# Two-block transformer: output tiles worked in pairs, more identity products, earlier small loads, one modulation chunk moved ahead

**Trace summary.** One profiled execution on the slowest core, in us unless ns is written; L12 is line 12 of the kernel. 1 busy time (PEld: TensorE's weight loads), 2 busy tenths in 40 slices (PEclk: granted clock), 3 DMA queues, 4 the chain that ended last, 5 costly groups with the idle time before them and its releaser, 6 DMA issues.

```text
span 3151.2 us, 32483 instructions
## 1 busy us (share of the span) xinstructions
PE 2928.3 (93%) x12980; PEld 1703.9 (54%) x12980; DVE 983.1 (31%) x1968; ACT 550.3 (17%) x1059; POOL 96.3 (3%) x169
## 2 busy tenths in 40 slices
PE   7999889988889998998998899999999999999998
PEld 3455534333335463433333686674884676674883
DVE  2545432312315453121111344343100434343001
ACT  1143311111111341111010113220000213310000
POOL 2100000000001000000000000001000000000000
PEclk9998889999999998999898999999999999999999
DMA  9413139999997345999999442224344332315342
GB/s 275 142 36 141 54 120 374 409 410 409 410 408 250 112 158 196 397 409 410 409 410 404 129 141 81 81 81 162 134 140 167 134 134 81 107 62 174 139 139 75
DMA packets 237361, 669.79 MB, mean 213 GB/s; under 512 B 8064, under 2 KB 18616, under 8 KB 237248
## 3 DMA queue, kind: packets, MB, share of 16 engines
q1 hardware_dynamic: 230432, 653.28, 55.1%
q0 software_dynamic: 6816, 14.94, 2.1%
HBM read 667.09 MB, written 2.90 MB: 213 GB/s over the span
## 4 chain that ended last, share of the span: by engine, by line
PE 73%; DMA 17%; DVE 5%; ACT 2%; issue 1%; SPq 1%; POOL 1%; DVEq 0%; ACTq 0%; POOLq 0%
PE bank L778 32%; DMA ring<-in_exp_w_up_dram 16%; PE bank L791 10%; PE bank L1342 8%; PE bank L1360 5%; PE bank L1001 3%; PE bank L306 2%; PE bank L1192 2%; PE bank L1137 1%; PE bank L1053 1%; PE bank L933 1%; SPq L511 1%; PE bank L832 1%; PE bank L1163 1%; PE bank L955 1%
## 5 line engine op out<-in xcount | busy, mean ns | idle before, releaser
L791 PE MATMUL bank<-ring,arena 128*64 128x512 f32 (+1 forms) x3072 | 712.6, 620 | 81.3 <-DMA ring<-in_exp_w_up_dram 46.7
L778 PE MATMUL bank<-arena,ring 128*128 128x256 f32 (+1 forms) x2496 | 531.5, 375 | 0.6 <-ACT arena L406 0.6
L791 PEld LDWEIGHTS bank<-ring,arena 128*64 128x64 f32 (+1 forms) x3072 | 215.7, 127 | 555.8 <-issue 477.2
L778 PEld LDWEIGHTS bank<-arena,ring 128*128 128x128 f32 x2496 | 465.3, 191 | 67.1 <-ACT arena L406 1.1
L778 PE MATMUL bank<-ring,arena 128*128 128x512 f32 (+1 forms) x1116 | 470.6, 582 | 3.2 <-DVE arena L2756 2.0
L778 PEld LDWEIGHTS bank<-ring,arena 128*128 128x128 f32 x1116 | 211.6, 191 | 251.9 <-issue 246.9
L1342 PE MATMUL bank<-ring,arena 128*128 128x512 f32 x640 | 295.5, 593 | 0.0
L1360 PEld LDWEIGHTS bank<-ring 128*128 128x128 f32 x1248 | 154.0, 192 | 42.0 <-issue 37.3
L2445 DVE COPY arena<-bank 128x512 f32<-128x512 f32 (+1 forms) x64 | 44.0, 688 | 424.5 <-PE bank L791 424.5
L306 PE MATMUL bank<-arena 128*128 128x128 f32 (+5 forms) x608 | 87.8, 291 | 86.2 <-DVE arena L2273 17.2
L1342 PEld LDWEIGHTS bank<-ring,arena 128*128 128x128 f32 x640 | 112.0, 191 | 92.8 <-issue 92.8
(11 more groups left out here) (298 smaller groups left out, 2286.8 us busy)
## 6 DMA issues: line engine op xcount, KB each, us to landing
ring<-in_exp_w_gate_dram SPq DMA_DIRECT2D x64, 2048.0 KB, 23.6
ring<-in_exp_w_up_dram SPq DMA_DIRECT2D x64, 2048.0 KB, 23.8
ring<-in_exp_w_down_dram SPq DMA_DIRECT2D x64, 2048.0 KB, 20.3
ring<-in_w_in_dram SPq DMA_DIRECT2D x42, 2048.0 KB, 7.7
ring<-in_ada_w_dram SPq DMA_DIRECT2D x24, 2048.0 KB, 12.3
ring<-in_w_ffn_up_dram SPq DMA_DIRECT2D x20, 2048.0 KB, 7.8
ring<-in_w_out_dram SPq DMA_DIRECT2D x8, 2048.0 KB, 10.0
ring<-in_w_ffn_down_dram SPq DMA_DIRECT2D x8, 2048.0 KB, 7.7
```

The lines of the kernel that those rows point to most:

```text
L778: last = mm(o, lhs(k), rhs(k), start=start and k == 0, stop=stop and k == kt - 1)
L791: last = mm(U(us[c])[g * rows:(g + 1) * rows, :], lhs(k), rhs(i, c), start=(k < 2), stop=(k >= KT - 2))
```

**Starting point.**

| | before |
|---|---|
| median of 3 runs | 3156.96 us (3151.11 to 3157.49) |
| the profiled execution | 3153.11 us |
| its span in the trace | 3151.2 us |
| mean granted TensorE clock | 0.961 |
| TensorE products busy | 2928.3 us (93%) |
| TensorE weight loads busy | 1703.9 us (54%) |
| VectorE busy | 983.1 us (31%) |
| ScalarE busy | 550.3 us (17%) |
| GpSimd busy | 96.3 us (3%) |

**Task.**

```python
def reference(x, c, ctx, ...):
    x = first_block(x, c, ctx, c_ctx, ada_w, ada_b, norm1_g, norm2_g, w_in, w_out, head_out_g, ...)
    return second_block(x, w_in_2, b_igate_2, b_fgate_2, g_mlstm_norm_2, conv_w_2, a_log_2, ...)

def _layer(x, w_in, b_igate, b_fgate, g_mlstm_norm, conv_w, a_log, dt_bias, g_gdn_norm, ...):
    proj = jnp.einsum('bsd,dn->bsn', x, w_in)
    qa, ka, va, oa, ia, fa, qkv_b, zb, beta_b, a_b, gate_a, gate_b = jnp.split(proj, SPLIT_POINTS, axis=-1)
    ...
```

**Patch.** Four parts. (1) In layer 0, output tiles 0 and 1, and then 2 and 3, are worked in turn, step by step; the table puts the fill ahead of them into 37 entries instead of 31 and leaves three later entries without a fill step, so that 26 steps (one pair) stand in the attention and the other pair behind it. Layer 1 keeps its tiles one by one. (2) Twelve identity products more ahead of the first attention scores, and ahead of the wait for `rank_ready` in the route. (3) Nine small loads of the second block are issued by GpSimd ahead of the expert loop of the first block's last layer; the gate weights have a semaphore of their own, which is waited for later. (4) The first modulation chunk of layer 1 is multiplied, and its rows copied, ahead of the last scatter of layer 0; in layer 1 two more modulation steps stand ahead of the norm.

```diff
@@ fill_table
-            until = 31 if l < DEPTH - 1 else 19
+            until = 37 if l < DEPTH - 1 else 19
...
+            else:
+                for i in (9, 18, 27):
+                    rest[i] = 0
             return table + rest
+
+        def output(l, out_tile):
+
+            if l == DEPTH - 1:
+                for t in tiles(l):
+                    yield from out_tile(t)
+                return
+            for t in (0, 2):
+                other = out_tile(t + 1)
+                for step in out_tile(t):
+                    yield
+                    next(other, None)
+                    yield
+                next(other, None)
@@ GpSimd, ahead of the expert loop
+                if l == DEPTH - 1:
+                    get(CAUSAL, A["c_causal_t"], "smalls2")
+                    get(PICK[:, 0:15], A["c_pick"], "smalls2")
+                    get_rows_2(0)
@@ GpSimd, second block (get_rows_2: the seven loads of rows and biases)
             for l in range(DEPTH):
+                if l:
+                    get_rows_2(l)
                 if l == 0:
-                    get(CAUSAL, A["c_causal_t"], "smalls2")
-                    get(STRICT, A["c_strict_t"], "smalls2")
-                    get(m2["levels"], A["c_levels"], "smalls2")
-                    get(PICK[:, 0:15], A["c_pick"], "smalls2")
+                    get(STRICT, A["c_strict_t"], "gates2")
+                    get(m2["levels"], A["c_levels"], "gates2")
...
                 for at, first, n in ((0, W2_BETA, 8), (32, W2_I, 4), (64, W2_F, 4), (96, W2_A, 8)):
-                    get(WG[:, :, at:at + n], ..., "smalls2")
+                    get(WG[:, :, at:at + n], ..., "gates2")
@@ TensorE
+        def keep_busy(n_products, lane):
+
+            u = bank_for(lane)
+            for i in range(n_products):
+                mm(U(u)[:, 0:P], ident[:, :], ident[:, :], start=True, stop=True)
+            return u
...
+            def begin(l):
+
+                nc.tensor.wait_ge(sem["rows_in"], pe.due("rows_in", 16 * (9 if l == 0 else 7)))
+                chunks[0] = 0
+                u = bank_for()
+                turn(U(u)[:, 0:92], ROWS[0:92, :]).then_inc(full[u % BANKS], 1)
+                if l == 0:
+                    nc.tensor.wait_ge(sem["silu_c"], pe.due("silu_c"))
+                for step in modulation(l, 0):
+                    pass
+
+            begin(0)
...
                 turn_qk(D_Q)
+                spare_for_scores = keep_busy(BUSY_PRODUCTS, RULE)
                 evacuated(qk)
...
-                    for t in tiles(l):
-                        yield from out_tile(t)
+                    yield from output(l, out_tile)
...
+                    u = keep_busy(BUSY_PRODUCTS, RULE)
                     nc.tensor.wait_ge(sem["rank_ready"], pe.due("rank_ready"))
-                    u = bank_for(RULE)
...
+                if l < DEPTH - 1:
+                    begin(l + 1)
                 nc.tensor.wait_ge(sem["moe_done"], pe.due("moe_done"))
                 scatter(CN, final=True)
@@ TensorE, second block
-                nc.tensor.wait_ge(sem["smalls2"], pe.due("smalls2", 16 * (15 if l == 0 else 11)))
+                nc.tensor.wait_ge(sem["smalls2"], pe.due("smalls2", 16 * (9 if l == 0 else 7)))
...
+                nc.tensor.wait_ge(sem["gates2"], pe.due("gates2", 16 * (6 if l == 0 else 4)))
                 u = bank_for()
                 product(U(u)[0:104, 0:SEQ], lambda k: WG[:, k, :], lambda k: XT2[:, k, :], KT).then_inc(full[u % BANKS], 1)
@@ VectorE (begin: the copies of the rows and mod_rows(0))
-                mod_rows(0)
                 mod_rows(1)
                 mod_cols(0)
                 if l == 0:
                     nc.vector.wait_ge(sem["tokens_in"], dv.due("tokens_in", 32))
-                normed(4)
-                for j in range(1, 4):
-                    if j < 3:
-                        mod_rows(j + 1)
-                    mod_cols(j)
+                    normed(4)
+                mod_rows(2)
+                mod_cols(1)
+                if l:
+                    normed(4)
+                mod_rows(3)
+                mod_cols(2)
+                mod_cols(3)
...
                 nc.vector.wait_ge(sem["moe_done"], dv.due("moe_done"))
+                if l < DEPTH - 1:
+                    begin(l + 1)
                 added(l, CN, final=True)
```

More of the change, by code:

```diff
@@ L219, in build @@
                   "hid_silu", "down_part", "xg_used", "xgc_ready", "group_in", "group_added", "moe_done",
-                  "smalls2", "vecs_ready", "mg_soft", "mg_rows", "mg_en", "mexp_in", "mexp", "ha_ready", "bg_exp", "bg_in",
+                  "smalls2", "gates2", "vecs_ready", "mg_soft", "mg_rows", "mg_en", "mexp_in", "mexp", "ha_ready", "bg_exp", "bg_in",
                   "bg_ln", "bg_rows", "conv_done", "sq_ready", "ss_ln", "cols_in", "mg_in", "e_in", "e_exp",
@@ L313, in put2 @@
             at2[0] += width
-        for name, width in (("causal", 256), ("strict", 128), ("levels", 1024), ("pick", 16), ("rows", P),
-                            ("cols", 112), ("vecs", 8), ("gate_rows", 2560), ("gate_cols", 104), ("ss", 64),
+        for name, width in (("causal", 256), ("rows", P), ("pick", 16), ("vecs", 8), ("strict", 128), ("levels", 1024),
+                            ("cols", 112), ("gate_rows", 2560), ("gate_cols", 104), ("ss", 64),
                             ("scratch", 2048)):
@@ L319, in build @@
         assert at2[0] <= m["x_at"], at2
+        assert 132 + 256 + P + 16 + 8 <= m["seq_dft_at"]
         base2 = m["x_at"] + 2 * D
@@ L435, in tiles, with lam_init @@
             return range(4) if l < DEPTH - 1 else range(2)
+        def lam_init(l):
+            return 0.8 - 0.6 * math.exp(-0.3 * l)
         def streams(l):
@@ L609, in get_first, with get_rows_2 @@
                 get(SGU, A["sgu_w"][l].rearrange("h p q -> p h q"), "smalls")
+            def get_rows_2(l):
+                get(m2["rows"][0:96, :], A["conv_w_2"][l].rearrange("i (t p) -> (i t) p", p=P), "smalls2")
+                get(m2["rows"][96:104, :], A["g_mlstm_norm_2"][l].rearrange("(k p) -> k p", p=P), "smalls2")
+                get(m2["rows"][104:105, :], A["g_gdn_norm_2"][l:l + 1, :], "smalls2")
+                for at, i, name, n in ((32, 0, "b_igate_2", 4), (64, 0, "b_fgate_2", 4), (96, 2, "dt_bias_2", 8), (0, 3, "a_log_2", 8)):
+                    get(VEC[at:at + n, i:i + 1], A[name][l].rearrange("(n a) -> n a", a=1), "smalls2")
             get(ident, A["c_ident"], "rows_in")
@@ L697, in _ @@
             for l in range(DEPTH):
+                if l:
+                    get_rows_2(l)
                 if l == 0:
-                    get(CAUSAL, A["c_causal_t"], "smalls2")
-                    get(STRICT, A["c_strict_t"], "smalls2")
-                    get(m2["levels"], A["c_levels"], "smalls2")
-                    get(PICK[:, 0:15], A["c_pick"], "smalls2")
-                get(m2["rows"][0:96, :], A["conv_w_2"][l].rearrange("i (t p) -> (i t) p", p=P), "smalls2")
-                get(m2["rows"][96:104, :], A["g_mlstm_norm_2"][l].rearrange("(k p) -> k p", p=P), "smalls2")
-                get(m2["rows"][104:105, :], A["g_gdn_norm_2"][l:l + 1, :], "smalls2")
+                    get(STRICT, A["c_strict_t"], "gates2")
+                    get(m2["levels"], A["c_levels"], "gates2")
                 for at, first, n in ((0, W2_BETA, 8), (32, W2_I, 4), (64, W2_F, 4), (96, W2_A, 8)):
-                    get(WG[:, :, at:at + n], A["w_in_2"][l, :, first:first + n].rearrange("(k p) n -> p k n", p=P), "smalls2")
-                for at, i, name, n in ((32, 0, "b_igate_2", 4), (64, 0, "b_fgate_2", 4), (96, 2, "dt_bias_2", 8), (0, 3, "a_log_2", 8)):
-                    get(VEC[at:at + n, i:i + 1], A[name][l].rearrange("(n a) -> n a", a=1), "smalls2")
+                    get(WG[:, :, at:at + n], A["w_in_2"][l, :, first:first + n].rearrange("(k p) n -> p k n", p=P), "gates2")
                 nc.gpsimd.wait_ge(sem["heads_done"], gp.due("heads_done"))
@@ L812, in _, with modulation @@
         def _(eng):
-            for l in range(DEPTH):
-                ns, nt = len(streams(l)), len(tiles(l))
+            rows_of = {}
+            def modulation(l, j, lane=ALL):
+                w = slot[next_chunk(PRE_SLOTS[l])]
+                u = rows_of[j] = bank_for(lane)
+                for k in range(KT):
+                    g = k % 4
+                    last = mm(U(u)[32 * g:32 * g + 32, :], m["silu_c"][:, 2 * k:2 * k + 32], w[:, k, :],
+                              start=(k < 4), stop=(k >= 4))
+                    if pending[0]:
+                        last.then_inc(sem["chunk_used"], 1)
+                        pending[0] = 0
+                    if k == 3:
+                        yield
+                last.then_inc(full[u % BANKS], 1)
+                yield
+            def begin(l):
                 nc.tensor.wait_ge(sem["rows_in"], pe.due("rows_in", 16 * (9 if l == 0 else 7)))
                 chunks[0] = 0
-                u = pe.unit()
```

(47 more changed lines are left out.)

**Predicted.** The prediction took TensorE as the limit around the change, with its waits and clock to be won: 7 + 3 - 5 + 9 + 4 + 2 = 20 us less, so 3137 us, in a range of 3122 to 3151.

**After the run.** About level: a run takes 0.29% less time than it did.

The changed kernel took 3148.07 us (median of 20 runs, 3142.71 to 3157.79), the kernel before 3157.6 us (20 runs, 3151.06 to 3166.11). The ratio is 0.9971 with a 95% interval of 0.9962 to 0.998: by it 9.2 us less (6.3 to 12.0), about half of the 20 us that were forecast.

A forecast was written before the change was run, and what follows sets the result against it.

The forecast's parts named there:

- The second block's start: Small loads done in the expert stage: TensorE waits only for the last residual add, 7 us less, plus 3 us by clock.
- GpSimd's issues: Layer 1's expert stage: nine issues of 0.53 us ahead of the first expert's copy move the whole stage, 5 us back.
- The pairs: Layer 0's output tiles: working in pairs covers norm waits in the attention, moves 17 us of work behind it; net 9 us less.
- The identity products: Route and ahead of the attention scores: they fill part of the waits there, 4 us less by a better clock.
- The modulation chunk: Layer 1's first chunk, moved ahead of layer 0's last scatter: about 2 us less.
- The rival of the forecast: Layer 0's attention, paced by VectorE and ScalarE, gets no shorter; the pair behind adds 17 us, time 3165 us; slower overall 0.08.

**Why the prediction was only half right.**

**Main cause of the outcome.** The kernel is faster because the second block no longer waits for its small loads, for which TensorE stood idle 9.4 us. With that part alone it took 10.1 us less (6.3 to 14.2), as much as the whole change with its 9.2. The other three parts add nothing to it together: by themselves the pairs took 6.3 us less (ratio 0.998), the identity products 1.3 us more (1.0004) and the modulation chunk 2.5 us more (1.0008, the last two with intervals that include no change).

**The second block's start: right in kind, too small.** The forecast was 7 us less waiting and 3 us by a better clock. From the last scatter to the second run of products it took 14.0 us instead of 27.4. I let TensorE wait for the residual's last add, 7 us sooner than the last load; but the first products need only the first token tile, which is ready earlier: in the changed kernel TensorE transposes it at 1740.08, before the last add at 1742.19. Up to the first product that gives 11.3 us. The other 2.1 us are the 16 products, 7.11 us instead of 9.25, at a granted clock of 1.00 instead of 0.79.

**GpSimd's issues: right.** The forecast was 5 us back, as nine issues stand ahead of the first expert's copy. The way to the first expert took 4.2 us more. With the issues behind the expert loop it took 19.8 us as before the change, the second block's start stayed as short, and the kernel took 15.2 us less than before the change (11.1 to 19.3) instead of 9.2.

**The pairs: the step that failed is that they cover the norms' waits.** The forecast was that 17 us of work move out from under the attention of layer 0 into the stretch behind it, and that working two output tiles in turn covers waits for the norms on top, 9 us net. With the pairs alone the move came out in size: the tail (from the attention's last value product to the next modulation product) was 16.5 us longer. But the attention with its fill became only 19 to 22 us shorter where 9 us net needed some 26, and the experts of layer 0 started 4.0 us sooner. The time fell by 6.3 us (2.8 to 9.8), which does not exclude 9 by itself. The waits tell more: over attention and tail TensorE had no product for 27.7 us before the change and for 29.7 us with the pairs alone, so on the whole nothing was covered. What the two stretches lost came with 7.6 us less product time for the same 1190 records; two kernels with unchanged code there had 1.1 and 4.7 us less too, so how much of the 7.6 us the pairs gave is open.

The waits only moved. In layer 0 TensorE waits 6.06 us at the pair's first attention step, because VectorE makes two norms in a row and the attention's weights come late; and in the tail the second tile's identity products wait 7.17 us in the changed kernel (8.04 with the pairs alone) for a bank that is freed only behind the second norm. Both tiles share two banks, so the first tile's products wait behind the second one's norm; that is read from the trace, and no run gave them more banks. In the whole change the tail is 20.8 us longer: one run of the route's identity products falls into it too.

**The identity products: no gain, as those ahead of the scores do not fill the wait they were put in.** The forecast was 4 us less by filled waits and a better clock. Alone they gave 1.3 us more (2.2 less to 4.7 more). Those ahead of the scores take a bank first and wait until it is free; in layer 1 they began 0.6 us before the wait ended that they were to fill, and put the scores off by 3.3 us (1.7 us with the identity products alone). In layer 0 they put them off by 1.0 us. Without them the first scores of the changed kernel came sooner by these 1.0 and 3.3 us, and the attention behind did not get longer; that kernel took 12.6 us less than the kernel before (8.8 to 16.4), which the time alone does not separate from the 9.2. Those in the route fill a real wait of 4.3 us in layer 0, which gives 1.0 us ahead of layer 0's experts; the same lines also run once in layer 0 where nothing is waited for, and add 2.4 us there.

**The modulation chunk: the wrong sign by the traces.** The forecast was 2 us less. Alone it gave 2.5 us more (1.3 less to 6.3 more), and in each of the four kernels that have it the way from the last scatter to the first projection of layer 1 was 2.7 us longer, 30.2 us instead of 27.5. Less idle time did not help, as VectorE's residual adds still set when the norm can begin (they ended 13.3 us behind the scatter's start in the changed kernel, 12.8 us in the one before), and what TensorE did behind them ran at a granted clock of 0.58 instead of 0.88: with the chunk alone the transposes ahead of the projection began as late behind the scatter as before (23.6 us against 23.5) and took 6.71 us instead of 4.13.

**The rival of the forecast** was that VectorE and ScalarE pace the attention, so that it does not get shorter by the steps taken out. It did get shorter, by 19 to 22 us with the pairs alone.

**The sum.** Forecast: 7 + 3 - 5 + 9 + 4 + 2 = 20 us. In the two traces, by starts of TensorE's rows behind the first projection, the loads gave 13.4 us and took 4.2; the attention of layer 0 gave 23.6 and its tail took 20.8; the scores came 1.0 us and 3.3 us later, the route ahead of the experts gave 1.0, the chunk took 2.7, and what is left is 0.7 us on the one side and as much on the other: 6.1 us less. The timed 9.2 us (6.3 to 12.0) are a little more, and the long attention stretches vary by 3 us where the code is the same. So the loads gave 9 us where 5 were forecast, and the three other parts together nothing that is clear of noise where 15 were forecast. That the time still lies within the forecast 3122 to 3151 us is partly luck: the second block's start gave 3.4 us more than its two terms, against 15 us that did not come. Why pairs and identity products together lengthen the tail by 20.8 us, where each alone adds 16.5 and 2.4, was not separated further.

**What to carry to other kernels.**

Before you give idle time a filler, look at what the filler itself waits for: a run of identity products that must first get a bank can begin just when the wait ends, and is then pure cost. Work moved out from under a long stage is safe only if what it needs (a second bank, another engine's turn) is not behind the same engine that made the wait. Small loads belong where their issuing engine has nothing to release: nine issues of half a microsecond cost 4.2 us ahead of the expert loop and nothing behind it.

**What the runs showed of the hardware.**

The clock fell where TensorE had been busier. In the stretch behind the last scatter of layer 0 it had 14.81 us of products in 16.60 us with the chunk ahead, at a granted clock of 0.86, and 11.73 us in 15.30 us without it, at 1.00; the next 14 to 15 us ran at 0.58 against 0.88. A mean granted clock between 0.5 and 1 mixes stretches at 1.2 and at 2.4 GHz: of the second block's first 16 products in the kernel before, at a mean of 0.79, the early ones start 0.85 us apart and the late ones 0.43 us. What set off the fall is open; no run isolates it.

How long a small load takes to land depended on when it was issued. These are the loads of `a_log` (8 values, one load for each layer of the second block), issue to landing, in the kernel before and in the changed one:

```profile
DMA to landing us min/median/max: 4.1/4.9/5.7
```

```profile
DMA to landing us min/median/max: 1.6/3.9/6.3
```

TensorE waited for the 5.7 us one: issued at 1735.6 us, with the DMA engines at a share of 1.07 until it landed (1 is all of them busy). In the changed kernel the same load, issued at 1253.2 us ahead of the expert loop, landed after 1.6 us, with the DMA engines at 0.03 meanwhile. Issued behind the expert loop, with the DMA engines at 1.04, it took 4.9 us. No run varies the traffic alone.

The Trainium skill (DMA: Bandwidth & Descriptors, section on the anatomy of one DMA on the GpSimd path) fits a DMA by a fixed part of about 2.0 us plus its bytes over the bandwidth, which for 32 bytes is an estimate of 2 us. The trace comes near it where the DMA engines were idle (1.6 us) and not where they were busy (4.9 and 5.7 us); there the measurement decides.
